# Five chunks of an input projection by token, turned by DMA, with the mixers' steps later

## The chip, the cores and the metric

One core of a Trainium2 chip runs the whole program. The metric is the device time of one execution in microseconds (us). TensorE (PE) multiplies matrices; PEld is its weight load. VectorE (DVE), ScalarE (ACT) and GpSimd (POOL) work on elements; SyncE (SP) issues most DMAs.

## The reference, cut to what matters

`x` is 256 tokens by 2048 channels, fp32. Two layers of a first block are followed by one layer of a second block. The change is in the second block's input projection and in what uses it:

```python
h = rms_norm(x, pre_mix_norm[l])
p = h @ w_in[l].astype(h.dtype)          # 2048 -> 5640
(q, k, v, z, b_gdn, a_gdn, lru_x, lru_gate, sgu_uv, sc_b, sc_c, sc_h) = _split(p, IN_SIZES)
y_a = gdn_mixer(q, k, v, z, b_gdn, a_gdn, ...)        # causal conv, SiLU, l2norm, chunked delta rule
y_b = rms_norm(rglru_mixer(lru_x, lru_gate, ...), grp_norm_w[l, 0])
y_c = rms_norm(sgu_mixer(sgu_uv, ...), grp_norm_w[l, 1])
y_d = rms_norm(short_conv_mixer(sc_b, sc_c, sc_h, ...), grp_norm_w[l, 2])
y = jnp.concatenate([y_a, y_b, y_c, y_d], axis=-1) @ w_out[l].astype(h.dtype)
x = x + rms_norm(y, post_mix_norm[l])
```

q, k, v and lru_x pass causal convolutions over the tokens, which the kernel makes with channels on the partitions and tokens along the free axis.

## The kernel before

**Weights.** All products are made from units of weights, 128x1024 fp32 (512 KB). SP loads a unit into the ring WS of 4 slots. ACT copies it to fp32r (WH, L859), DVE subtracts to get the low part (WL, L1480): the "split" of the unit. PE multiplies activations (XT, high and low part) with both, three products for each pair. A load waits until DVE has split the unit 4 places before (s_lo); ACT's copy of unit i waits until PE has finished unit i-4 (s_pe); PE waits for DVE's split of the unit.

**The projection.** The second block's input projection has 11 chunks of 512 columns, 8 units each: lru_x (units 0 to 7), lru_gate, q, k, v (32 to 39), z, sgu_v, sgu_u, sc_c, sc_h, sc_b. A chunk goes one of two ways. By channel (chunk_T2), the weights are the stationary operand and the output has channels on partitions; DVE evicts it from PSUM with one 128x1024 product with a row of scales (evac_scaled, L1490). By token (chunk_N), the activations are stationary and the output has tokens on partitions; ACT evicts it with two 128x512 activations (L1036). Only z, sgu_v and sgu_u are by token before.

**The steps.** Beside unit u each engine also does "step u" of the mixers: mixers2_pe, mixers2_act and mixers2_dve compare u with a table of numbers (LRU_CONV_AT, DECAY_AT, CONV_AT, ...), written out by hand. In step u DVE first evicts (if u ends a chunk by channel), then does its mixer work, then splits unit u+4; in the steps marked long the split comes first. ACT first splits unit u+4, then does its mixer work; in the last step of a chunk by token the eviction stands between the two. PE does its part behind the matmuls of unit u. Each engine works in program order, so a step that waits holds all behind it.

**The steps that the prediction speaks of.** LRU_CONV_AT to LRU_RMS_AT: convolution, gates, scan and rms of the LRU mixer; at LRU_SQ_AT ACT issues three DMAs for the SGU mixer, and at LRU_RMS_AT ACT takes a square root (L638) of a column sum of PE. GCUM_AT: a small product of PE that waits for that root. DECAY_AT, DECAY_T_AT, DECAY_EXP_AT, DECAY_MASK_AT: the decay matrices `dec` and `decT` (L1265 to L1280). CONV_AT: the three convolutions of q, k, v on DVE, four steps each: the first step is four TENSOR_SCALAR (L1180), each later one four SCALAR_TENSOR_TENSOR of 128x256 (L1186). SILU_AT: ACT's SiLU and square of q, then of k, (v: SiLU alone) (L703, L707). L2_AT: PE sums the squares, ACT takes the root, DVE the reciprocal; L2_ROW_AT: PE spreads it.

**Turning by DMA.** The first block's gated hidden chunks and the second block's FFN are already by token and turned: POOL takes the 16-bit halves of the words apart (L1757, two copies), SP issues four DMA transposes (L342) behind the weight load of a given unit, and POOL puts the halves together again (L1763, two copies). s_words and s_turned count these.

Of the kernel before, what the change touches and what calls it, by code (L numbers as in the profile page):

```python
# [122 lines left out]
KK_AT, K_TURN_AT, KQ_AT, P_TURN_AT = 42, 43, 44, 45
POWER_AT, PRODUCT_AT = [46 + 2 * r for r in range(5)], [47 + 2 * r for r in range(5)]
V_TURN_AT, GATED_AT, WU_AT = 52, (53, 55, 54), 57
STATE_AT, CHUNK_AT = (0, 61, 64, 67), (59, 62, 65, 68)
GDN_SQ_AT, GDN_RMS_AT, GDN_TURN_AT, Z_AT = 69, 70, 71, 50
SGU_GELU_AT, SGU_MEAN_AT, SGU_NORM_AT, SGU_U_AT, SGU_W_AT, SGU_MIX_AT, SGU_RMS_AT, SGU_TURN_AT = 56, 57, 60, 71, 69, 73, 74, 76
# [4 lines left out]
def build(nc, a, out, stop=None):  # L133
    with ExitStack() as ctx:  # L134
# [202 lines left out]

        def turn_planes(queue, planes):

            for w in range(2):  # L340
                for t in range(NT):
                    queue.dma_start_transpose(plane_chan[:, w, :, t * P:(t + 1) * P], planes[:, w, t, :]).then_inc(s_turned, 16)  # L342

        @block.sync
        def _(sp):
            def load(q, i, src, width, turn=None):

                sp.wait_ge(s_lo, 4 * q + i + 1)
# [87 lines left out]
            for l in range(DEPTH):  # L436
# [14 lines left out]
                with sp.Fori(1, 11) as j:  # L451
                    glu_loads(j, (22 * l + 2 * j - 1, plane_tok, 2))
# [1023 lines left out]
        def _(dve):  # L1476
# [229 lines left out]
            dve.memset(onec, 1.0)  # L1706
            for v in (qkv_pad[:, :, 0:3], sc_pad[:, :, 0:2], lru_pad[:, :, 0:3]):
# [587 lines left out]
```

## Time and profile before

| | |
|---|---|
| time, 3 runs | median 3277.83 us, 3277.53 to 3279.18 |
| time of the profiled execution | 3278.15 us |
| its span | 3276.4 us |
| PE busy | 3255.2 us, 99% of the span |
| DVE, ACT, POOL busy | 2041.8, 1634.3, 265.0 us |
| granted clock of PE | 0.999 of full speed |

The span counts from the first to the last instruction of the profiled execution. PE is busy in nearly all of it: the time is the sum of what PE does and the few places where it stands idle. The second block's input projection runs from about 2138 to 2457 us.

### The profile page before, as it was taken

How to read it: one execution, taken by the hardware profiler on the slowest of the kernel's cores; microseconds unless marked ns; L12 is line 12 of the kernel's file. 1: busy time of each engine (PE TensorE's matmuls, PEld its weight loads, DVE VectorE, ACT ScalarE, POOL GpSimd, SP SyncE). 2: the span in 40 equal slices, each digit the busy share in tenths (PEclk: the TensorE clock that was granted, in tenths of full speed). 3: DMA queues.
4: the chain of work that ended last, by engine and by line, in shares of the span. 5: the costliest groups of instructions: out<-in, count | busy, mean ns of one | idle time of the engine just before them, and what ended most of it. 6: DMA issues, size and time to landing. Idle time of an engine off the chain costs nothing. (4 is left out here: it accounts for less than half of the span.)

```text
span 3276.4 us, 43551 instructions
## 1 busy us (share of the span) xinstructions
PE 3255.2 (99%) x16179; PEld 2760.4 (84%) x16179; DVE 2041.8 (62%) x2449; ACT 1634.3 (50%) x2039; POOL 265.0 (8%) x180
## 2 busy tenths in 40 slices
PE   9999999999999999999999999999999999999999
PEld 8888888888888988888888888899898888888887
DVE  6876655555444787665555544477665777777544
ACT  5565544444443556554444444365544655555443
POOL 0000011111000000001111100000000122222000
PEclk9999999999999999999999999999999999999999
DMA  7645677777766664567777776645356677777664
GB/s 230 181 136 166 181 205 206 206 206 202 218 194 193 186 181 129 173 182 204 205 205 206 208 213 197 193 148 174 114 157 205 193 217 211 220 218 217 216 194 162
DMA packets 364799, 626.70 MB, mean 191 GB/s; under 512 B 117912, under 2 KB 120445, under 8 KB 364669
## 3 DMA queue, kind: packets, MB, share of 16 engines
q1 hardware_dynamic: 359693, 615.49, 63.8%
q10 hardware_dynamic: 4976, 9.44, 0.9%
q8 instruction: 87, 1.43, 0.2%
q14 instruction: 43, 0.35, 0.0%
HBM read 599.66 MB, written 2.10 MB: 184 GB/s over the span
## 5 line engine op out<-in xcount | busy, mean ns | idle before, releaser
L1480 DVE TENSOR_TENSOR WL<-WS,WH 128x1024 fp32r<-128x1024 f32 x1120 | 1427.6, 1279 | 1085.9 <-ACT WH L859 1085.1
L859 ACT ACTIVATE WH<-WS 128x1024 fp32r<-128x1024 f32 x1120 | 1186.2, 1061 | 1503.7 <-PE PS L2051 1472.2
L2051 PE MATMUL PS<-WH,XT 128*128 128x512 f32 x5952 | 1829.7, 391 | 0.5 <-ACT XT L874 0.5
L2051 PEld LDWEIGHTS PS<-WH,XT 128*128 128x128 f32 x5952 | 1116.8, 188 | 231.6 <-issue 1.1
L2051 PE MATMUL PS<-WL,XT 128*128 128x512 f32 x2976 | 1128.7, 389 | 0.0
L2051 PEld LDWEIGHTS PS<-WL,XT 128*128 128x128 f32 x2976 | 559.0, 188 | 114.5
L2051 PE MATMUL PS<-WH,HT 128*128 128x512 f32 x2112 | 567.8, 389 | 0.0
L2051 PEld LDWEIGHTS PS<-WH,HT 128*128 128x128 f32 x2112 | 396.3, 188 | 82.3 <-DVE WL L1480 0.2
L2051 PE MATMUL PS<-XT,WH 128*128 128x256 f32 x1792 | 337.0, 287 | 1.6 <-ACT XT L874 1.4
L2051 PE MATMUL PS<-WL,HT 128*128 128x512 f32 x1056 | 327.5, 389 | 0.0
L2051 PEld LDWEIGHTS PS<-XT,WH 128*128 128x128 f32 x1792 | 284.3, 193 | 3.5 <-ACT PR L907 1.5
L2051 PE MATMUL PS<-XT,WL 128*128 128x256 f32 x896 | 254.4, 284 | 0.0
L2051 PEld LDWEIGHTS PS<-WL,HT 128*128 128x128 f32 x1056 | 198.2, 188 | 41.3
L1748 POOL COPY T<-T 128x1024 uint16<-128x1024 uint16 x44 | 66.4, 1538 | 1533.0 <-DVE T L1154 1533.0
L2051 PEld LDWEIGHTS PS<-XT,WL 128*128 128x128 f32 x896 | 172.9, 193 | 0.1
L1757 POOL COPY SCR<-SCR 128x1024 uint16<-128x1024 uint16 x44 | 44.6, 1043 | 762.6 <-ACT SCR L808 762.6
L1596 DVE SCALAR_TENSOR_TENSOR SCR<-SCR,PR 128x256 f32<-128x256 f32 x240 | 101.3, 481 | 0.0
L2051 PE MATMUL PS<-SCR 128*128 128x256 f32 (+3 forms) x648 | 100.1, 300 | 0.5 <-DVE SCR L1335 0.5
L1763 POOL COPY T<-XL 128x1024 uint16<-128x1024 uint16 x44 | 77.6, 1810 | 247.6 <-DMA XL<-SCR 247.6
L1752 POOL COPY T<-XL 128x1024 uint16<-128x1024 uint16 x44 | 76.2, 1776 | 240.4 <-DMA XL<-T 240.4
L2051 PEld LDWEIGHTS PS<-SCR 128*128 128x128 f32 (+1 forms) x648 | 88.6, 191 | 7.7 <-DVE SCR L1335 0.9
L1428 DVE SCALAR_TENSOR_TENSOR T<-T,C 128x256 f32<-128x256 f32 x176 | 73.6, 483 | 9.4 <-ACT T L815 9.4
(275 smaller groups left out, 1183.8 us busy)
## 6 DMA issues: line engine op xcount, KB each, us to landing
WS<-in_w_in_dram SPq DMA_DIRECT2D x232, 512.0 KB, 3.7
WS<-in_w_gate_dram SPq DMA_DIRECT2D x176, 512.0 KB, 4.4
WS<-in_w_up_dram SPq DMA_DIRECT2D x176, 512.0 KB, 3.9
WS<-in_w_down_dram SPq DMA_DIRECT2D x176, 512.0 KB, 4.5
WS<-in_ffn_up_dram SPq DMA_DIRECT2D x176, 512.0 KB, 4.4
WS<-in_w_out_dram SPq DMA_DIRECT2D x96, 512.0 KB, 4.1
WS<-in_ffn_down_dram SPq DMA_DIRECT2D x88, 512.0 KB, 4.3
T<-in_g_post_mix_dram ACTq DMA_DIRECT2D x4, 512.0 KB, 5.9
```

The source lines that it names most:

```text
L859: act.activation(WH[:, i % RING, :], WS[:, i % RING, :], ACT.Copy).then_inc(s_hi, 1)
L1428: ins = dve.scalar_tensor_tensor(out=f3((T2, T3)[g])[:, n, :], in0=ffn_pad[:, n, k:k + S], scalar=conv_j[:, k, g, n:n + 1], in1=f3((T2, T3 ...
L1480: dve.tensor_tensor(WL[:, i % RING, :], WS[:, i % RING, :], WH[:, i % RING, :].bitcast(F32), ALU.subtract).then_inc(s_lo, 1)
L1596: dve.scalar_tensor_tensor(out=acc[:, n, :], in0=hpad[:, n, j:j + S], scalar=w, in1=acc[:, n, :], op0=ALU.mult, op1=ALU.add).then_inc(s_cv, 1)
L1748: ins = pool.tensor_copy(plane_tok[:, w, :, :], h_words[:, :, :, w])
L1752: ins = pool.tensor_copy(hT_words[:, :, :, w], plane_chan[:, w, :, :])
L1757: ins = pool.tensor_copy(ffn_planes[:, w, :, :], ffn_words[:, :, :, w])
L1763: ins = pool.tensor_copy(pad_words[:, :, :, w], plane_chan[:, w, :, :])
L2051: return pe.matmul(o, w, r, start=start, stop=stop, skip_group_check=True)
```

## The change

Five chunks (lru_x, lru_gate, q, k, v) are made by token. ACT evicts each into `in_tok`; POOL takes the halves apart (`in_planes`), SP issues four DMA transposes behind the weight load of unit 8k+17 (k is 0 for lru_x, 4 for v), and POOL puts them together at the place that the mixers read. The mixers wait for s_words in place of the eviction. The LRU steps stand 8 units later, the GDN steps 8 or 7, sgu_ws, SGU_MIX, SGU_RMS and SGU_TURN 5 or 3; the last steps (SC_*, *_SPLIT_AT) stay. The buffers in_tok, in_planes and in_chan lie where sc_b, sc_c and sc_pad are used later, so the edge of sc_pad is cleared in step 63.

```diff
-BY_TOKEN2 = ("z", "sgu_v", "sgu_u")
+TURNED2 = ("lru_x", "lru_gate", "q", "k", "v")
+BY_TOKEN2 = TURNED2 + ("z", "sgu_v", "sgu_u")
...
-CONV_AT, SILU_AT, L2_AT, L2_ROW_AT = (29, 34, 46), (33, 38, 50), (35, 40), (36, 41)
+CONV_AT, SILU_AT, L2_AT, L2_ROW_AT = (33, 41, 53), (37, 45, 57), (39, 47), (40, 48)
...
             for n, c in enumerate(IN2.values()):
-                chunk512(q + 2 * n, a["w_in_2"][0], slice(c, c + CHUNK))
+                turn = (W2 + 2 * (n - 2) + 1, in_planes, 1, in_chan) if 0 <= n - 2 < len(TURNED2) else None
+                chunk512(q + 2 * n, a["w_in_2"][0], slice(c, c + CHUNK), turn=turn)
...
                 if name in BY_TOKEN2:
                     product_done(q, 8 * c + 7)
+                    if c == 0:
+                        act.wait_ge(s_rinv, 2 * (2 * LB + 1))
+                    elif name in TURNED2:
+                        act.wait_ge(s_words, W2 + 2 * c - 1)
+                    dst = in_tok if name in TURNED2 else dst2[name]
                     for t in range(NT):
-                        ins = act.activation(dst2[name][:, t, :], PS[:, IN2_BASE[c] + t, :], ACT.Copy, scale=rinv[:, t:t + 1])
+                        ins = act.activation(dst[:, t, :], PS[:, IN2_BASE[c] + t, :], ACT.Copy, scale=rinv[:, t:t + 1])
...
+            if u == SC_EDGE_AT:
+                dve.wait_ge(s_words, WF)
+                dve.memset(sc_pad[:, :, 0:2], 0.0)
...
-                if u == 8:
-                    evac_scaled(2 * LB, q, 7, IN2_BASE[0], dst2["lru_x"])
...
+            for k, name in enumerate(TURNED2):
+                pool.wait_ge(s_freeN, NB + k + 1)
+                for w in range(2):
+                    ins = pool.tensor_copy(in_planes[:, w, :, :], in_words[:, :, :, w])
+                ins.then_inc(s_words, 1)
+                pool.wait_ge(s_turned, 64 * (11 * DEPTH + k + 1))
+                for w in range(2):
+                    ins = pool.tensor_copy(turned_words[name][:, :, :, w], in_chan[:, w, :, :])
+                ins.then_inc(s_words, 1)
```

DVE's order from the splits of units 27 and 28 on, before. L1265 to L1273 write dec, decT and what follows from them, L1278 masks both, L1180 and L1186 are the first steps of q's convolution.

```order
L1480 TENSOR_TENSOR WL<-WS,WH 128x1024 [waits s_hi] x2
L1265 TENSOR_SCALAR SCR<-PS,SM 128x128 [waits s2_eg,s2_gcum]
L1269 TENSOR_TENSOR SCR<-SCR,C 128x1024 [waits s2_dve_chain]
L1480 TENSOR_TENSOR WL<-WS,WH 128x1024 [waits s_hi]
L1267 TENSOR_SCALAR SCR<-PS,SM 128x128 [waits s2_eg,s2_gcum]
L1273 TENSOR_TENSOR SM<-PS,SM 64x8 x2
L1480 TENSOR_TENSOR WL<-WS,WH 128x1024 [waits s_hi] x2
L1278 TENSOR_TENSOR SCR<-SCR,C 128x1024 [waits s2_de] x2
L1280 TENSOR_TENSOR SM<-SM 128x8 [waits s2_fac2]
L1480 TENSOR_TENSOR WL<-WS,WH 128x1024 [waits s_hi]
L1180 TENSOR_SCALAR SCR<-SCR,PR 128x256 [waits s_freeT]
```

The same stretch of the changed kernel, from the splits of units 34 to 36 on (L1289 to L1297 are the decay, L1302 the masks, L1204 and L1210 the convolution, L1507 the split):

```order
L1507 TENSOR_TENSOR WL<-WS,WH 128x1024 [waits s_hi] x3
L1289 TENSOR_SCALAR SCR<-PS,SM 128x128 [waits s2_eg,s2_gcum]
L1293 TENSOR_TENSOR SCR<-SCR,C 128x1024 [waits s2_dve_chain]
L1204 TENSOR_SCALAR SCR<-SCR,PR 128x256 [waits s_words]
L1507 TENSOR_TENSOR WL<-WS,WH 128x1024 [waits s_hi]
L1291 TENSOR_SCALAR SCR<-PS,SM 128x128 [waits s2_eg,s2_gcum]
L1297 TENSOR_TENSOR SM<-PS,SM 64x8 x2
L1210 SCALAR_TENSOR_TENSOR SCR<-SCR,PR 128x256 [waits s2_qconv,s_words]
L1507 TENSOR_TENSOR WL<-WS,WH 128x1024 [waits s_hi]
L1302 TENSOR_TENSOR SCR<-SCR,C 128x1024 [waits s2_de] x2
L1304 TENSOR_TENSOR SM<-SM 128x8 [waits s2_fac2]
```

Before, the four steps of the convolution came behind the masks (steps 29 to 32 behind 28). Now its first step stands in the step of dec (33), the second in that of decT (34), the third in 35 (an L1210 and a split that repeat the rows above, ahead of L1302) and the fourth behind the masks in 36.

ACT's order in the changed kernel around the end of v's chunk (step 39): L878 is ACT's split, L1060 the new eviction, L733 the root of q's norm, for which DVE and then PE's L2_ROW step wait. Before, the root stood directly behind a split.

```order
L722 ACTIVATE SCR<-SCR 128x1024 [waits s2_qconv]
L726 ACTIVATE XL<-SCR 128x1024 [waits s2_cn,s2_qsilu]
L878 ACTIVATE WH<-WS 128x1024 [waits s_pe,s_stage2]
L1060 ACTIVATE SCR<-PS,SM 128x512 [waits s_pe]
L733 ACT_TABLE_LOAD [waits s2_g]
L733 ACTIVATE SM<-PS,SM 128x8 [waits s2_l2sum]
```

The eviction of a chunk has moved from DVE to ACT, in front of ACT's mixer work of that step.

SP's order in the changed kernel at the first turned chunk; before, it issued 88 weight loads with nothing between them.

```order
L365 DMA WS<-in_w_in_2_dram 128x2x512 [waits s_lo] x17
L365 DMA WS<-in_w_in_2_dram 128x2x512 [waits s_words,s_lo]
L353 DMA_TRANSPOSE SCR<-SCR 128x4x128 x4
L365 DMA WS<-in_w_in_2_dram 128x2x512 [waits s_lo] x7
```

Behind the load of unit 17, and of every eighth after it up to 49, four transposes now stand ahead of the next load.

## Rows read from the trace of the kernel before

**Rows 1.** The page: span, and PE's busy time with its share and instructions.

```profile
span 3276.4 us, 43551 instructions
...
PE 3255.2 (99%) x16179; PEld 2760.4 (84%) x16179; DVE 2041.8 (62%) x2449; ACT 1634.3 (50%) x2039; POOL 265.0 (8%) x180
```

**Rows 2.** Waits of PE, whole span: us in total, times, longest.

```profile
PE PS L2151 <- POOLq L1742: 6.1, 1, 6.1
PE PS L2151 <- DVE x L1562: 4.0, 5, 0.8
PE PS L2051 <- ACT XT L874: 1.9, 6, 1.1
PE PS L2051 <- DVE SCR L1335: 0.5, 1, 0.5
```

**Rows 3.** Two windows: busy us (count) of each engine, PE clock, DMA.

```profile
2426.00:2456.00 30.00, 30.00 (x252) 30.00 (x252) 22.28 (x33) 15.10 (x22) 0.00 (x0) 1.00 0.62 190
2480.00:2510.00 30.00, 30.00 (x134) 24.86 (x133) 15.65 (x13) 13.75 (x17) 0.00 (x0) 1.00 0.69 228
```

**Rows 4.** Timeline of PE: start, us, line, tiles, count. Steps LRU_SCAN, DECAY, unit 30, L2.

```profile
2197.47 0.40 PE L2051 MATMUL PS<-XT,WH 128*128 128x256 f32 x2
...
2224.14 1.95 PE L2051 MATMUL PS<-C,SM 128*128 128x128 f32 x16
2225.84 0.36 PE L2051 MATMUL PS<-XT,WH 128*128 128x256 f32 x1
...
2237.31 0.42 PE L2051 MATMUL PS<-XT,WH 128*128 128x256 f32 x2
...
2254.72 1.91 PE L2051 MATMUL PS<-C,XL 128*128 128x1 f32 x16
```

**Rows 5.** Timeline of DVE, steps 25 to 32 (split is L1480).

```profile
2227.90 2.16 DVE L1265 TENSOR_SCALAR SCR<-PS,SM 128x128 f32<-128x128 f32 x8
2231.24 1.22 DVE L1480 TENSOR_TENSOR WL<-WS,WH 128x1024 fp32r<-128x1024 f32 x1
2232.37 2.15 DVE L1267 TENSOR_SCALAR SCR<-PS,SM 128x128 f32<-128x128 f32 x8
2236.07 1.23 DVE L1480 TENSOR_TENSOR WL<-WS,WH 128x1024 fp32r<-128x1024 f32 x1
2238.34 2.35 DVE L1278 TENSOR_TENSOR SCR<-SCR,C 128x1024 f32<-128x1024 f32 x2
2241.83 1.14 DVE L1180 TENSOR_SCALAR SCR<-SCR,PR 128x256 f32<-128x256 f32 x4
2244.02 1.67 DVE L1186 SCALAR_TENSOR_TENSOR SCR<-SCR,PR 128x256 f32<-128x256 f32 x4
2250.70 1.67 DVE L1186 SCALAR_TENSOR_TENSOR SCR<-SCR,PR 128x256 f32<-128x256 f32 x4
```

**Rows 6.** Timeline of ACT: the LRU square, a late weight, root, q's square, an eviction.

```profile
2209.20 1.06 ACT L673 ACTIVATE T<-SCR 128x1024 f32<-128x1024 f32 x1 [0.75 <-DVE SCR L1251]
2217.45 1.06 ACT L859 ACTIVATE WH<-WS 128x1024 fp32r<-128x1024 f32 x1 [4.13 <-DMA WS<-in_w_in_dram]
2219.82 0.48 ACT L638 ACTIVATE XL<-PS,SM 128x256 f32<-128x256 f32 x1
...
2253.50 1.06 ACT L707 ACTIVATE XL<-SCR 128x1024 f32<-128x1024 f32 x1
...
2303.77 1.25 ACT L1036 ACTIVATE SCR<-PS,SM 128x512 f32<-128x512 f32 x2
```

**Rows 7.** Timeline of the second block's FFN: POOL, DVE and SP at turned chunks.

```profile
2631.34 4.62 POOL L1763 COPY T<-XL 128x1024 uint16<-128x1024 uint16 x2 [11.53 <-DMA XL<-SCR]
...
2632.86 1.88 DVE L1480 TENSOR_TENSOR WL<-WS,WH 128x1024 fp32r<-128x1024 f32 x1 [0.36 <-ACT WH L859]
...
2602.79 5.14 SPq L342 DMA_TRANSPOSE XL<-SCR  x4
```

**Rows 8.** Windows at the program's end: last figures PE clock, DMA share, GB/s.

```profile
3268.00:3272.00 4.00, 0.33 (x2) 0.00 (x0) 3.96 (x8) 0.98 (x3) 0.00 (x0) 1.00 0.65 262
3272.00:3276.00 4.00, 0.00 (x0) 0.00 (x0) 0.91 (x2) 0.00 (x0) 0.00 (x0) 0.54 0.68 262
```

More of the change, by code:

```diff
@@ L119 @@
 GATES_MM_AT, GATES_AT, GATES_DONE_AT = 9, 10, 12
-LRU_CONV_AT, LRU_MIX_AT, LRU_A_AT, LRU_SCAN_AT, LRU_SQ_AT, LRU_RMS_AT = 8, 13, 15, 17, 19, 22
-GCUM_AT, DECAY_AT, DECAY_T_AT, DECAY_EXP_AT, DECAY_MASK_AT = 24, 25, 26, 27, 28
-CONV_AT, SILU_AT, L2_AT, L2_ROW_AT = (29, 34, 46), (33, 38, 50), (35, 40), (36, 41)
[L123 to L128, printed above, removed]
+LRU_CONV_AT, LRU_MIX_AT, LRU_A_AT, LRU_SCAN_AT, LRU_SQ_AT, LRU_RMS_AT = 16, 21, 23, 25, 27, 30
+GCUM_AT, DECAY_AT, DECAY_T_AT, DECAY_EXP_AT, DECAY_MASK_AT = 32, 33, 34, 35, 36
+CONV_AT, SILU_AT, L2_AT, L2_ROW_AT = (33, 41, 53), (37, 45, 57), (39, 47), (40, 48)
+KK_AT, K_TURN_AT, KQ_AT, P_TURN_AT = 49, 50, 51, 52
+POWER_AT, PRODUCT_AT = [53 + 2 * r for r in range(5)], [54 + 2 * r for r in range(5)]
+V_TURN_AT, GATED_AT, WU_AT = 59, (60, 62, 61), 64
+STATE_AT, CHUNK_AT = (0, 68, 71, 74), (66, 69, 72, 75)
+GDN_SQ_AT, GDN_RMS_AT, GDN_TURN_AT, Z_AT = 76, 77, 78, 50
+SGU_GELU_AT, SGU_MEAN_AT, SGU_NORM_AT, SGU_U_AT, SGU_W_AT, SGU_MIX_AT, SGU_RMS_AT, SGU_TURN_AT = 56, 57, 60, 71, 74, 76, 77, 79
+SC_EDGE_AT = 63
 SC_MUL_AT, SC_CONV_AT, SC_OUT_AT, SC_SQ_AT, SC_RMS_AT, SC_SPLIT_AT = 80, 81, 87, 88, 90, 91
@@ L214, in build @@
         NF = NB + len(BY_TOKEN2)
-        WF = 22 * DEPTH
+        W2 = 22 * DEPTH
+        WF = W2 + 2 * len(TURNED2)
         qkv_pad = scr(0, 12, S + 3)
@@ L231, in build @@
         state = scr(21560, 4, P)
+        in_tok = scr(6180, NT, 512)
+        in_words = flat(in_tok).bitcast(U16).rearrange("p (t n w) -> p t n w", t=NT, w=2)
+        in_planes = scr(7204, 1024).bitcast(U16).rearrange("p (w t n) -> p w t n", w=2, t=NT)
+        in_chan = scr(8232, 1024).bitcast(U16).rearrange("p (w n s) -> p w n s", w=2, n=4)
+        words = lambda at, n, width: scr(at, n * width).bitcast(U16).rearrange("p (n s w) -> p n s w", n=n, w=2)
+        qkv_words = words(0, 12, S + 3)[:, :, 3:3 + S, :]
+        turned_words = dict(lru_x=words(9260, 4, S + 3)[:, :, 3:3 + S, :], lru_gate=words(10296, 4, S),
+                            q=qkv_words[:, 0:4], k=qkv_words[:, 4:8], v=qkv_words[:, 8:12])
         dst2 = dict(lru_x=lru_pad[:, :, 3:3 + S], lru_gate=lru_gate, q=qkv_pad[:, 0:4, 3:3 + S], k=qkv_pad[:, 4:8, 3:3 + S],
@@ L335, in build, with turn_planes @@
         block = ctx.enter_context(nc.Block())
-        def turn_planes(queue, planes):
+        def turn_planes(queue, planes, chan):
             for w in range(2):
                 for t in range(NT):
-                    queue.dma_start_transpose(plane_chan[:, w, :, t * P:(t + 1) * P], planes[:, w, t, :]).then_inc(s_turned, 16)
+                    queue.dma_start_transpose(chan[:, w, :, t * P:(t + 1) * P], planes[:, w, t, :]).then_inc(s_turned, 16)
         @block.sync
@@ L355, in load @@
                 if turn:
-                    turn_planes(sp, turn[1])
+                    turn_planes(sp, turn[1], turn[3])
             def chunk512(q, w, c, first=False, turn=None):
@@ L451, in _ @@
                 with sp.Fori(1, 11) as j:
-                    glu_loads(j, (22 * l + 2 * j - 1, plane_tok, 2))
+                    glu_loads(j, (22 * l + 2 * j - 1, plane_tok, 2, plane_chan))
                 q3 = q2 + U_UP // 4
@@ L473, in _ @@
             for j in range(1, 11):
-                ffn_loads(j, ((WF + 4 * j - 3, ffn_planes, 1), (WF + 4 * j - 1, ffn_planes, 1)))
+                ffn_loads(j, ((WF + 4 * j - 3, ffn_planes, 1, plane_chan), (WF + 4 * j - 1, ffn_planes, 1, plane_chan)))
             q += U_UP // 4
-            down_proj(q, a["ffn_down_2"][0], {0: (WF + 41, ffn_planes, 1), 2: (WF + 43, ffn_planes, 1)})
+            down_proj(q, a["ffn_down_2"][0], {0: (WF + 41, ffn_planes, 1, plane_chan), 2: (WF + 43, ffn_planes, 1, plane_chan)})
             for t, c0, c1 in STORES:
@@ L626, in in2_done, with in2_ready @@
             engine.wait_ge(s_freeN if name in BY_TOKEN2 else s_freeT, (NB if name in BY_TOKEN2 else TB) + same.index(name) + 1)
+        def in2_ready(engine, name):
+            if name in TURNED2:
+                engine.wait_ge(s_words, W2 + 2 * TURNED2.index(name) + 2)
+            else:
+                in2_done(engine, name)
         def mixers2_act(act, u):
@@ L668, in mixers2_act @@
                 act.activation(f3(T1), f3(T1), ACT.Sqrt, scale=-1.0).then_inc(s_lsq, 1)
-                in2_done(act, "lru_gate")
+                in2_ready(act, "lru_gate")
                 act.activation(lru_gate, lru_gate, ACT.Gelu_apprx_tanh).then_inc(s_lsq, 1)
@@ L1231, in mixers2_dve @@
                 k = u - LRU_CONV_AT
-                in2_done(dve, "lru_x")
+                in2_ready(dve, "lru_x")
                 causal_taps(dve, lru_xc, lru_pad, 0, 4, L_CW, L_CB, s_lc, 0, 4 * k, 4 * k + 4)
@@ L1283, in mixers2_dve @@
                 if 0 <= k < 4:
-                    in2_done(dve, "qkv"[g])
+                    in2_ready(dve, "qkv"[g])
                     causal_taps(dve, qkvT, qkv_pad, 4 * g, 12, GDN_CW, None, s_qc, 16 * g, 4 * k, 4 * k + 4)
@@ L1706, in _ @@
             dve.memset(onec, 1.0)
-            for v in (qkv_pad[:, :, 0:3], sc_pad[:, :, 0:2], lru_pad[:, :, 0:3]):
+            for v in (qkv_pad[:, :, 0:3], lru_pad[:, :, 0:3]):
                 dve.memset(v, 0.0)
@@ L1758, in _ @@
                 ins.then_inc(s_words, 1)
-                pool.wait_ge(s_turned, 64 * (11 * DEPTH + k + 1))
+                pool.wait_ge(s_turned, 64 * (11 * DEPTH + len(TURNED2) + k + 1))
                 if k:
@@ L2244, in _ @@
                 if name in BY_TOKEN2:
-                    chunk_N(q, 8 * c, base, beside)
+                    chunk_N(q, 8 * c, base, beside, x_ready(2 * LB) if c == 0 else None)
                 else:
```

2 lines of the change are left out of this document (1 added, 1 removed).

## The prediction

> **What bounds the kernel now.** I read the page first: PE is busy for 3255.2 of 3276.4 us [rows 1]. Then PE's waits: 12.8 us in all, and in the whole mixer stretch of the second block only one of 0.5 us [rows 2]. So time comes from two things: the pace of PE's matmuls, and the cover of DVE's and ACT's work, that is, how long ahead of PE a unit's split is ready. The windows give the pace. In 30 us PE does 252 matmuls of 256 columns, or 134 of 512 [rows 3]; without the two that overlap each edge that is 0.120 us and 0.227 us. A unit is 24 of the one or 12 of the other: 2.88 us by channel, 2.72 us by token.
>
> The timelines give the cover. Unit 30's split starts at 2236.07 and takes 1.23 [rows 5], so it ends at 2237.30; PE starts the unit with the second matmul of the row at 2237.31, at 2237.43 [rows 4]. The cover is 0.13 us. DVE works without a rest here because it had waited for the decay inputs until 2227.90. Any DVE work added between those two times stalls PE.
>
> **The change, part by part.**
>
> PE's pace. Forty units become 0.16 us shorter: -6.4 us; the first unit starts in another order, I take 0.1 back. **-6.3 us.** The trace's matmuls of 512 columns cost a little less than two of 256. The Trainium skill (TensorE: Matmul & The Clock Gate, Back-to-back issue gap) gives columns over 2.4 GHz plus about 2.5 ns; by that 480 fewer matmuls would save only 1.2 us (an estimate from the page), and the sum below would end 5 us higher. The rows say 13 ns for each matmul saved, in both forms in this very stretch of the program, so I give that rule no chance here.
>
> Evictions. DVE loses five of 128x1024 and ACT gains five pairs of 1.25 us [rows 6]. DVE's relief lies at units 8, 15, 23, 31 and 39. ACT has idle time, but in two places the pair is in a chain: at step 23 ahead of the LRU activations, and at steps 39 and 47 ahead of the root of the norms.
>
> Stall A, GCUM. From unit 17's start (the LRU_SCAN step, second matmul of the row at 2197.47, so 2197.59 [rows 4]) to ACT's square at 2209.20 [rows 6] are 11.6 us. With the square ACT issues three DMAs, and the weight load behind them arrives late: ACT waits 4.1 us, to 2217.45, and the root ends at 2219.82 + 0.48 = 2220.30, 11.1 us after the square [rows 6]. PE's GCUM product waits for the root. It stands 8 units behind the start of the SCAN unit: before, 8 x 2.88 = 23.0 us, above 22.7. Now 8 x 2.72 + 0.14 = 21.9 us, while the chain is 22.7 plus up to 1.25 for the eviction. **+1.6**, between 0.8 and 2.1.
>
> Stall B, unit 38. I count from PE's start of the decay product, before at 2224.14 [rows 4]. DVE starts dec 3.76 later (2227.90), and its split of the step starts 3.34 after that (2231.24); from 2232.37 to 2236.07, 3.70 us, it makes decT [rows 5]. Now a convolution step is put in each. The first takes 1.05 to the next start (1.14 less the overlap of 0.09 that following rows show), a later one 1.60 (1.67), a split 1.14 [rows 5]. So: 3.76 + 3.34 + 1.05 + 1.14 + 3.70 + 1.60 + 1.22 = 15.8 us until unit 38's split is done. PE: the product takes 1.70 (2224.14 to 2225.84 [rows 4]) and four units 10.88: ready for unit 38 at 12.6. **+3.2.**
>
> Stall C, L2 of q. DVE goes on: third convolution step, split, masks 2.35 [rows 5], fourth step. From 15.73: + 1.60 + 1.14 + 2.35 + 1.67 = 22.5. Before, the fourth step began at 2250.70 [rows 5], ended at 2252.37, and ACT's square ended at 2253.50 + 1.06 = 2254.56 [rows 6], 2.2 us later, just ahead of PE's sums at 2254.72 [rows 4]. Now the square ends at 24.7, and PE is ready at 15.8 + 2 x 2.72 = 21.3. **+3.4.** The old cover here was 0.2 us. Behind PE's wait nothing new goes late, since DVE's next splits are done meanwhile. The masks' inputs (ACT's exponentials, 1.1 us after decT) are hidden by the third convolution step.
>
> POOL. Each chunk adds two copies to take apart and two to put together. In the FFN a pair holds POOL for 4.62 us, and DVE's split beside it takes 1.88 in place of 1.23 [rows 7]: the two engines take turns. The pair's 4.62 us hold at least one DVE instruction of 1.2 us for each copy, which leaves some 1.2 us in which a copy runs alone; so long can one copy hold a DVE that has no rest. By the Trainium skill (SBUF — State Buffer, Who interferes with whom) a DVE instruction with two SBUF inputs and a GpSimd one that reads SBUF shut each other out for the whole instruction; the split is one, and the row agrees. In the stretch from A to C fall k's two packing copies, its two unpacking copies, and the end of q's: k's transposes are issued behind load 41, after unit 37's split, at about 9.4 of the count above; with 5.14 us of issue [rows 7] and some 1.5 us of landing k's unpacking starts at 16, amid stall C. Nil if all hit idle DVE, 6 x 1.2 = 7 us at most; I take half of the four copies' and a little: **+3.0.**
>
> SP. The transposes take SP 5.14 us [rows 7] between two weight loads. The next load is wanted one split later, and ring and cover are three units, 8.2 us, with the same pattern hidden in the FFN at the same pace. **0**; up to 3 us where the cover is already small.
>
> The rest. The roots at 39 and 47 stand 1.25 later than before behind the eviction; product and SGU steps now share step 57; GDN_TURN has one step more in front. Together 0 to 2.5, **+1.0**. The wait of 0.5 us [rows 2] came from SGU work that met the state steps; that pairing is gone: **-0.5**. The last moved step, 79, is four units ahead of the first split that reads it (83), and lengthens nothing.
>
> Sum: -6.3 + 1.6 + 3.2 + 3.4 + 3.0 + 1.0 - 0.5 = **+5.4 us**. The profiled execution took 3278.15 (span 3276.4 plus 1.75), so its successor 3283.55; the median stands 0.3 under it: **3283.3 us**, 0.17% more.
>
> **The rivals.** A measurement here tells about 0.2% from no change, 6.6 us.
>
> 1. *The backlog is smaller or hidden*: DVE starts the decay earlier, or POOL's copies all fall on idle time. For it: DVE was busy for only 22.3 of 30 us in the by-channel window [rows 3]. Against: 0.13 us of cover where it counts [rows 4, 5]. Without POOL and A: +0.8, 3279; without any stall -6.8, 3271. Chance 0.13, of which 0.04 lies beyond -0.2%.
>
> 2. *The other side: PE's clock falls in the gap ahead of the L2 sums.* B and C with POOL are stands of 3 to 6 us with 5 us of work between, where the longest of PE's waits outside the program's start was 0.8 us [rows 2]. At the end PE's last matmul falls into the window 3268 to 3272 at full clock, and in the next 4 us window the granted clock is 0.54, so it fell to the lower level, 1.2 GHz, about 4 us after PE's work [rows 8]. A stretch at half clock costs its length in work lost: 2.5 to 3.5 us for 5 to 7 us of low clock, an estimate from the end's 4 us. It decides if the gap passes 4 us: 3286. The skill's page on TensorE (What's actually happening) says that an idle stretch lowers the clock; the end of this trace agrees. Chance 0.17.
>
> 3. *Weights late or POOL in full*: the transposes delay the load behind stall A by 1 to 3 us, and all six copies hold DVE: +5.4 + 3 + 2, 3287 to 3289. For it: the 4.1 us that three DMAs of ACT cost one weight load [rows 6]. Chance 0.15.
>
> 4. *Forecast*: 3280.5 to 3286, chance 0.55, of which 0.40 within 0.2%.
>
> **How the numbers follow.** Faster 0.04 (rival 1's end). Same: 0.40 + 0.09 of rival 1 + 0.02 of rival 2 = 0.51. Slower: 0.15 + 0.15 + 0.15 = 0.45. The range leaves the two far ends out: 3277 to 3289.
>
> **What would show it.** Units of 2.72 us through unit 63; PE's waits in the stretch with 3 us on DVE's split near unit 38 and 3 to 6 on ACT's square ahead of the L2 sums (the squares' 128x1 matmuls), 1 to 2 on ACT's root; splits of DVE of 2 us beside POOL's copies. I am wrong if PE does not wait there (then 3271), if the granted clock dips, or if the largest wait is for a weight load.

## The result, and the profile after

The changed kernel takes 3286.86 us (median of 9 runs, 3286.19 to 3287.75), the kernel before 3277.83 (median of 9, 3277.32 to 3279.20). The ratio is 1.0027, with a 95% interval of 1.0017 to 1.0037: slower by 9.0 us. Forecast were 3283.3, or 5.4 us more; the range went from 3277 to 3289. The profiled execution took 3286.42 with a span of 3284.6 us.

PE's busy time on the page did not grow, though the span did by 8.2 us (before: [rows 1]):

```profile
span 3284.6 us, 42641 instructions
...
PE 3255.2 (99%) x15699; PEld 2737.7 (83%) x15699; DVE 2045.8 (62%) x2444; ACT 1638.8 (50%) x2050; POOL 289.4 (9%) x200
```

PE has 480 matmuls less. That 3255.2 stayed the same hides two things that cancel: the shorter units, and matmuls that ran at a lower clock. The waits of PE show the new idle time; L1507 is DVE's split, L726 the square of q, L657 the root of the LRU norm ([rows 2] has the same view of before; the rows left out lie outside the projection):

```profile
PE PS L2085 <- DVE WL L1507: 3.9, 4, 3.4
PE PS L2085 <- ACT XL L726: 3.2, 1, 3.2
...
PE PS L2085 <- ACT XL L657: 0.7, 1, 0.7
PE PS L1988 <- ACT SCR L747: 0.4, 1, 0.4
PE PS L2051 <- DVE SCR L1385: 0.3, 1, 0.3
```

Three rows are the forecast's stalls: 3.4 at unit 38 (B), 3.2 ahead of the L2 sums (C), 0.7 at GCUM (A). The timeline of PE from unit 38 on shows them, and what the forecast's sum did not have:

```profile
2256.05 0.39 PE L2085 MATMUL PS<-WH,XT 128*128 128x512 f32 x1
2259.84 0.50 PE L2085 MATMUL PS<-WH,XT 128*128 128x512 f32 x1 [3.40 <-DVE WL L1507]
2260.18 0.39 PE L2085 MATMUL PS<-WL,XT 128*128 128x512 f32 x1
...
2261.33 1.05 PE L2085 MATMUL PS<-WH,XT 128*128 128x512 f32 x2
2262.19 0.63 PE L2085 MATMUL PS<-WL,XT 128*128 128x512 f32 x1
...
2264.63 0.50 PE L2085 MATMUL PS<-WH,XT 128*128 128x512 f32 x1 [0.19 <-DVE WL L1507]
...
2270.83 3.34 PE L2085 MATMUL PS<-C,XL 128*128 128x1 f32 x16 [3.17 <-ACT XL L726]
2274.03 0.77 PE L2085 MATMUL PS<-WH,XT 128*128 128x512 f32 x1
```

From 2261.33 to 2262.19 two matmuls of 512 columns take 0.43 us each; at full speed one takes 0.227 [rows 3]. The 16 sums take 3.34 us, before 1.91 [rows 4]. The windows confirm it. Their columns are the window, its length, the busy time and count of PE, PEld, DVE, ACT and POOL, the granted clock of PE, the DMA share and GB/s:

```profile
2256.00:2260.00 4.00, 0.59 (x3) 0.17 (x3) 3.95 (x9) 3.24 (x5) 0.00 (x0) 1.00 0.83 192
2260.00:2264.00 4.00, 4.00 (x12) 3.00 (x12) 4.00 (x5) 1.30 (x2) 2.95 (x2) 0.60 0.44 131
2264.00:2268.00 4.00, 3.48 (x14) 2.17 (x12) 4.00 (x7) 0.00 (x0) 0.00 (x0) 0.97 0.47 131
2268.00:2271.00 3.00, 0.17 (x2) 0.20 (x2) 2.78 (x4) 2.43 (x3) 0.00 (x0) 1.00 0.11 14
2271.00:2278.00 7.00, 7.00 (x26) 6.19 (x26) 2.77 (x3) 4.28 (x6) 2.03 (x2) 0.51 0.68 222
2278.00:2282.00 4.00, 4.00 (x27) 3.61 (x26) 1.36 (x2) 1.06 (x1) 0.00 (x0) 1.00 0.45 132
```

The clock was at its lower level, 1.2 GHz, twice: for 3.4 us from 1.0 us behind the end of the wait at unit 38, and for 6.8 us from 0.2 us behind the end of the one at the sums. DVE is busy for all but 0.05 us of the first three windows: it is the engine that PE waits for. Its timeline there:

```profile
2241.54 1.23 DVE L1225 TENSOR_TENSOR SCR<-SCR,XL 128x1024 f32<-128x1024 f32 x1
2242.68 5.17 DVE L1507 TENSOR_TENSOR WL<-WS,WH 128x1024 fp32r<-128x1024 f32 x3
2247.77 2.15 DVE L1289 TENSOR_SCALAR SCR<-PS,SM 128x128 f32<-128x128 f32 x8
...
2258.57 1.22 DVE L1507 TENSOR_TENSOR WL<-WS,WH 128x1024 fp32r<-128x1024 f32 x1
2259.71 3.74 DVE L1210 SCALAR_TENSOR_TENSOR SCR<-SCR,PR 128x256 f32<-128x256 f32 x4
...
2266.85 1.66 DVE L1210 SCALAR_TENSOR_TENSOR SCR<-SCR,PR 128x256 f32<-128x256 f32 x4
```

and POOL's copies that lie beside it:

```profile
2241.88 3.76 POOL L1782 COPY SCR<-SCR 128x1024 uint16<-128x1024 uint16 x2 [4.92 <-ACT SCR L1060]
2260.28 2.95 POOL L1786 COPY SCR<-SCR 128x1024 uint16<-128x1024 uint16 x2 [14.64 <-DMA SCR<-SCR]
```

The three splits took 5.17 us beside the packing of k, and the convolution step took 3.74 beside its unpacking, against 1.66 for the same step with no copy beside it.

**The account.** From the start of unit 0 to that of unit 87 PE takes 315.80 us before (2138.11 to 2453.91) and 324.69 after (2137.50 to 2462.19): +8.9. Pace: -6.0 (measured in the last experiments). Recorded waits in the stretch: 8.4 in place of 0.5, +7.9. Each stop also costs some 0.15 to 0.27 us that its record lacks: from 2256.05 to 2259.84 are 3.79 us, 3.56 more than a matmul's 0.227 and not 3.40, and the first pair behind it stands 0.34 apart; seven stops more than before, about +1.5 (an estimate from these two distances). Half of the 10.2 us at low clock: +5.1. The sum is +8.5.

### The profile page after: what moved, and what is told of

The parts are those of the page before. It is cut to its first block, busy times and chain, and to the rows that moved or that the text cites. A ratio compares the mean times of both kernels' runs of the same rounds, so it can differ in the third digit from the quotient of the medians.

```text
span 3284.6 us, 42641 instructions
## 1 busy us (share of the span) xinstructions
PE 3255.2 (99%) x15699; PEld 2737.7 (83%) x15699; DVE 2045.8 (62%) x2444; ACT 1638.8 (50%) x2050; POOL 289.4 (9%) x200
## 4 chain that ended last, share of the span: by engine, by line
PE 96%; DVE 2%; ACT 1%; issue 0%; DMA 0%; SPq 0%; DVEq 0%; ACTq 0%
PE PS L2085 95%; PE PS L2185 1%; PE PS L1873 0%; DVE WL L1507 0%; DVE x L1589 0%; PE PS L1841 0%; DVE SCR L1569 0%; DMA WS<-in_w_in_dram 0%; DVE SCR L1210 0%; ACT XL L962 0%; PE PS L1884 0%; DMA ROWS<-in_conv_w_dram 0%; ACT XT L893 0%; PE PS L2011 0%; SPq L437 0%
## 5 line engine op out<-in xcount | busy, mean ns | idle before, releaser
L1507 DVE TENSOR_TENSOR WL<-WS,WH 128x1024 fp32r<-128x1024 f32 x1120 | 1431.8, 1282 | 1085.2 <-ACT WH L878 1084.4
L2085 PE MATMUL PS<-WH,XT 128*128 128x512 f32 x6272 | 1934.6, 392 | 4.6 <-DVE WL L1507 3.9
L878 ACT ACTIVATE WH<-WS 128x1024 fp32r<-128x1024 f32 x1120 | 1184.2, 1060 | 1502.8 <-PE PS L2085 1470.2
L2085 PEld LDWEIGHTS PS<-WH,XT 128*128 128x128 f32 x6272 | 1178.4, 188 | 251.5 <-DVE WL L1507 5.8
L2085 PE MATMUL PS<-WL,XT 128*128 128x512 f32 x3136 | 1192.5, 390 | 0.0
L2085 PEld LDWEIGHTS PS<-WL,XT 128*128 128x128 f32 x3136 | 589.7, 188 | 120.4
L2085 PE MATMUL PS<-XT,WH 128*128 128x256 f32 x1152 | 218.8, 287 | 1.4 <-ACT XT L893 1.1
L2085 PEld LDWEIGHTS PS<-XT,WH 128*128 128x128 f32 x1152 | 183.6, 193 | 2.7 <-ACT PR L926 1.4
L2085 PE MATMUL PS<-XT,WL 128*128 128x256 f32 x576 | 163.7, 284 | 0.0
L2085 PEld LDWEIGHTS PS<-XT,WL 128*128 128x128 f32 x576 | 111.4, 193 | 0.0
```

The costliest lines, as they stand in the source:

```text
L878: act.activation(WH[:, i % RING, :], WS[:, i % RING, :], ACT.Copy).then_inc(s_hi, 1)
L1507: dve.tensor_tensor(WL[:, i % RING, :], WS[:, i % RING, :], WH[:, i % RING, :].bitcast(F32), ALU.subtract).then_inc(s_lo, 1)
L2085: return pe.matmul(o, w, r, start=start, stop=stop, skip_group_check=True)
```

## The experiments

The kernel before took 3278.7 to 3278.8 us in the runs beside the experiments, 0.9 more than in the first ones. So the changed kernel was run once more, beside experiments 9 to 11:

> The changed kernel once more, beside runs of the others, as their base: the kernel before took 0.9 us more there than in its first runs, so this one should take 3287 to 3288.5, with the two waits of 3 us and the two stretches at half clock.

It took 3287.71 us (8 runs, 3285.18 to 3289.24; ratio 1.0026, 1.0015 to 1.0037), with both waits (3.40 and 3.14) and both low stretches; its wait at GCUM was 1.23. Of its second low stretch 0.5 us lay in the stop itself. The experiments are read against 3287.7 and 3278.7. The theory was: DVE's backlog stops PE twice, the stops lower PE's clock, and POOL's copies lengthen the backlog. Its rivals: POOL and the transposes are the cause by themselves, or late weights.

**1. q's convolution out of the decay steps.**

```diff
-CONV_AT, SILU_AT, L2_AT, L2_ROW_AT = (33, 41, 53), (37, 45, 57), (39, 47), (40, 48)
+CONV_AT, SILU_AT, L2_AT, L2_ROW_AT = (37, 41, 53), (41, 45, 57), (43, 47), (44, 48)
```

> The changed kernel with q's convolution, SiLU, L2 and L2_ROW at 37, 41, 43, 44 in place of 33, 37, 39, 40: no convolution step stands in a decay step any more. Theory (backlog of DVE, then PE's clock): two convolution steps of 1.05 and 1.60 us leave the count ahead of unit 38, so PE's wait there falls from 3.4 to below 1.8 us, that ahead of the L2 sums from 3.2 to about 1, the clock stays at 1.00 in both places, and the time is 3277 to 3281. Rival (POOL and the transposes are the cause): POOL holds DVE as before, the waits only move, 3284 to 3287.

3281.05 us (11 runs), at the upper edge of the range expected and 6.7 under the changed kernel. The waits of PE:

```profile
PE PS L2085 <- DVE WL L1507: 3.3, 4, 1.2
...
PE PS L2085 <- ACT XL L657: 1.2, 1, 1.2
PE PS L2085 <- ACT XL L726: 0.8, 1, 0.8
PE PS L2085 <- DVE SM L1316: 0.8, 1, 0.8
```

No wait is over 1.25 us, and the granted clock is 1.00 in every window of the stretch. The rival that puts it all on POOL falls: POOL's copies are all still there. But the backlog was only spread: two new waits of 1.19 and 0.66 stand at units 40 and 42, and DVE still has no rest:

```profile
2260.00:2270.00 10.00, 8.81 (x40) 6.93 (x38) 10.00 (x13) 4.34 (x5) 6.02 (x4) 1.00 0.64 206
```

**2. The steps alone.** The kernel before with the table of the changed one (all its lines, from LRU_CONV_AT to SGU_TURN_AT); the chunks stay by channel.

> The kernel before with the table of steps of the changed one and all five chunks by channel: no new eviction on ACT, no POOL work, no transposes, units of 2.88 us. Theory: the steps alone make the two waits, 2 to 3 us on the split of unit 38 and 3 us ahead of the L2 sums, and the clock falls at least after one of them: 3283 to 3286. Rival (turning makes the loss, the steps are free): no wait over 1 us, 3277 to 3279.

3286.8 us (9 runs; ratio 1.0026, 1.0016 to 1.0036): 0.8 over the expected range, and 8 us more than before without any turning. The waits at unit 38 and ahead of the sums and the low clock are there, though the second wait is 1.4 us where 3 were expected:

```profile
PE PS L2051 <- DVE WL L1480: 2.8, 1, 2.8
...
PE PS L2051 <- ACT XL L707: 1.4, 1, 1.4
```

```profile
2263.00:2267.00 4.00, 3.81 (x19) 3.81 (x20) 4.00 (x8) 1.66 (x2) 0.00 (x0) 0.57 0.50 137
2268.00:2273.00 5.00, 3.57 (x31) 3.40 (x30) 4.11 (x9) 3.14 (x4) 0.00 (x0) 1.00 0.35 100
2273.00:2277.00 4.00, 4.00 (x17) 3.42 (x17) 3.70 (x4) 2.42 (x3) 0.00 (x0) 0.59 0.95 321
```

So the table of steps alone is enough for the loss. Going by token in this table adds about 1 us net: it wins the 6 us of pace and loses 7 again. Of these 4.3 go to POOL's copies (experiment 5); that the rest goes to the shorter units, which give less cover, is inferred.

**3 and 4. Unused matmuls where PE stands idle.**

```diff
+FILL = (14, 20)
+            def fill(n):
+                for _ in range(n):
+                    mm(PS[:, 7, :], XT[:, 0, 0, 0:P], XT[:, 0, :, :].rearrange("p a b -> p (a b)"), True, True)
...
+                    if 8 * c + i == 39:
+                        fill(FILL[1])
                     mixers2_pe(pe, mm, 8 * c + i)
+                    if 8 * c + i == 37:
+                        fill(FILL[0])
```

> The changed kernel with matmuls of 512 columns that nothing uses, 14 behind unit 37 and 20 ahead of the L2 sums, 3.2 and 4.5 us of PE's work where it stands idle. Theory (the clock falls because PE stands idle): the granted clock stays at 1.00 through units 38 to 40 and the time falls by what ran at half clock behind the last wait, 3.2 us: 3282.5 to 3285; the time won at unit 38 (1.7 us) is lost again in a longer wait ahead of the L2 sums. Rival (the clock falls for another reason, or the idle time alone counts): no change or the fillers' cost, 3286.5 to 3289.

> As the first filler kernel, with 14 and 13 unused matmuls: the 20 were 1.5 us too long, since the time that the clock had hidden at unit 38 came back as a wait at unit 39. Theory (clock price 3.2 us behind the last wait): clock 1.00 throughout, 1.5 us under the first filler kernel and 3.2 under the changed one, 3283.5 to 3284.7. Rival (the fillers only take the place of waits): 3286 to 3287.

Both missed their range: 3286.22 (10 runs) and, with 14 and 13, 3285.98 (10 runs), 1.5 and 1.7 us under the changed kernel where 3.2 was expected. The times by themselves lie nearer to the rivals than to the theory, so the case for the clock rests on the traces. In the first the clock stayed at 1.00, and its mean was 0.999 in all ten executions (0.999 or more in the kernel before, 0.998 or less in the changed one):

```profile
2262.00:2268.00 6.00, 4.25 (x19) 3.19 (x18) 6.00 (x7) 0.08 (x1) 1.99 (x2) 1.00 0.46 148
2268.00:2273.00 5.00, 5.00 (x25) 4.15 (x23) 4.10 (x7) 3.66 (x4) 0.00 (x0) 1.00 0.32 92
2273.00:2280.00 7.00, 7.00 (x47) 6.35 (x47) 2.88 (x4) 4.12 (x6) 2.02 (x2) 1.00 0.68 212
```

but the fillers held PE too long: the square ended at 2270.40 + 1.06 and the sums began at 2272.79:

```profile
2268.26 4.70 PE L2086 MATMUL PS<-XT 128*128 128x512 f32 x20
2272.79 1.84 PE L2086 MATMUL PS<-C,XL 128*128 128x1 f32 x16
```

Without fillers the sums begin 0.14 us behind the square (2269.63 + 1.06, then 2270.83 above), so 1.2 us were lost. From PE's start of the projection to the V turn this kernel takes 216.2 us (2137.81 to 2354.02), the changed one in its second profile 218.2 (2138.00 to 2356.18): 2.0 less. With the 1.2 given back, less the 0.1 by which its wait at GCUM was shorter, the clock's price is about 3.1 us. That is an estimate from one profiled execution of each, and that of the filler kernel was its fastest; by the medians it is 1.5 + 1.2 = 2.7. It is not the whole 5.1, because at unit 38 the slow matmuls filled time in which PE would have waited anyway: the wait at unit 39 is 1.75 with fillers and 0.19 without.

The shorter filler let the sums begin 0.14 us behind the square again, which wins the 1.2, but its clock fell once more, for 3.4 us from 0.8 us behind the sums on, and that cost 1.7. A wait of 1.79 at unit 39 and one of 0.23 had come ahead of it:

```profile
2272.01 1.92 PE L2086 MATMUL PS<-C,XL 128*128 128x1 f32 x16 [0.23 <-ACT XL L727]
```

```profile
2274.00:2279.00 5.00, 5.00 (x20) 4.05 (x20) 1.62 (x3) 2.99 (x5) 2.02 (x2) 0.66 0.61 204
```

**5. POOL's copies cut to a few elements.**

```diff
-                    ins = pool.tensor_copy(in_planes[:, w, :, :], in_words[:, :, :, w])
+                    ins = pool.tensor_copy(in_planes[0:1, w, 0, 0:2], in_words[0:1, 0, 0:2, w])
...
-                    ins = pool.tensor_copy(turned_words[name][:, :, :, w], in_chan[:, w, :, :])
+                    ins = pool.tensor_copy(turned_words[name][0:1, 0, 0:2, w], in_chan[0:1, w, 0, 0:2])
```

> The changed kernel with POOL's twenty copies for the five chunks cut to a few elements each, so that the mixers get no data of these chunks (POOL clears the buffers once, in unit 8); the transposes are still issued and landed. Theory: POOL holds DVE for 4 to 5 us over the stretch, and its copies in units 33 to 40 lengthen both waits by 1 to 1.5 us: PE's waits in the stretch are 4 us shorter in all, 3281 to 3284 (lower if the clock then stays up). Rival (POOL costs what the forecast took at most, or nothing): 3279 or 3286 to 3287.

3283.43 us (10 runs), 4.3 under the changed kernel and in the range expected. DVE's same steps:

```profile
2242.68 1.23 DVE L1225 TENSOR_TENSOR SCR<-SCR,XL 128x1024 f32<-128x1024 f32 x1
2243.83 3.49 DVE L1507 TENSOR_TENSOR WL<-WS,WH 128x1024 fp32r<-128x1024 f32 x3
...
2259.77 1.67 DVE L1210 SCALAR_TENSOR_TENSOR SCR<-SCR,PR 128x256 f32<-128x256 f32 x4
...
2264.84 1.67 DVE L1210 SCALAR_TENSOR_TENSOR SCR<-SCR,PR 128x256 f32<-128x256 f32 x4
```

From the product behind the LRU norm to the end of q's convolution DVE takes 23.8 us, with the copies 27.0 (2241.54 to 2268.51): 3.1 us for POOL (3.6 without the 0.5 in which DVE could rest here). Of that 2.1 reached PE: its waits at GCUM, at unit 38 and ahead of the sums are 1.4, 3.0 and 1.6 here against 1.2, 3.4 and 3.1, where 4 us less was expected. Another 1.7 is the clock: the second low stretch is 3.4 us here, 6.8 there. So the time came out as expected, but in part for another reason. The splits went from 3.49 to 5.17 beside the copies, the convolution step from 1.67 to 3.74. The Trainium skill (SBUF — State Buffer, Who interferes with whom) has the rule that a DVE instruction with two SBUF inputs and a GpSimd one that reads SBUF lock each other out; the trace agrees.

**6 and 7. The SGU loads later,** in the changed kernel and on top of experiment 1.

```diff
+SGU_LOAD_AT = 49
...
-
+            if u == SGU_LOAD_AT:
                 act.dma_start(sgu_lnw, a["sgu_ln_w_2"].to_broadcast((P, 512))).then_inc(s_w2, 16)
```

> The changed kernel with the three SGU loads of ACT issued at step 49 in place of 27. Theory: load 34 is not held up any more (4.2 us of waiting for it on ACT), so the root of the LRU norm is in time: PE's wait at GCUM falls from 0.7-1.4 us to 0, the wait at unit 38 to about 2.9, that ahead of the L2 sums stays at 3 or more, and the clock still falls: 2 to 3 us under the changed kernel, 3284 to 3285.5. Rival (the late weight is the transposes' doing, or the backlog takes all that is won): the wait at GCUM stays, 3286.5 to 3288.

> The kernel with q later (3281.05) with the SGU loads at step 49 as well. Theory: its waits of 1.25 at GCUM and 1.2 at unit 38 go, since both come from the late weight; those at units 40 and 42 and around the L2 sums (1.2, 0.7, 0.9, 0.8 us) stay, since there DVE and POOL have no rest: 3277.5 to 3279. Rival (the loads matter only where DVE is late already): 3280 to 3281.5.

3284.98 us (10 runs, 3283.29 to 3287.04), 2.7 less, and 3278.77 (11 runs), 2.3 less than experiment 1: the size expected in both. ACT's wait for that weight fell:

```profile
2236.87 1.06 ACT L878 ACTIVATE WH<-WS 128x1024 fp32r<-128x1024 f32 x1 [4.17 <-DMA WS<-in_w_in_dram]
...
2234.71 1.07 ACT L879 ACTIVATE WH<-WS 128x1024 fp32r<-128x1024 f32 x1 [1.84 <-DMA WS<-in_w_in_dram]
```

The first row is the changed kernel, the second the one with the loads at 49. A later wait of 2.72 is gone, and so is PE's wait at GCUM: what the late weight costs here comes from ACT's loads, not from the transposes. The weight load right behind the four transposes takes 3.65 us from issue to landing without ACT's loads and 6.64 with them; in the kernel before, with ACT's loads and no transpose, four took 7.1 to 8.8. In the first kernel both big waits stay (2.98 and 3.18). The clock falls as before, the second time for 10.2 us; the profiled execution was the slowest of its ten, and 0.3 us under that of the changed kernel.

**8. The steps spread.** A table with more units between DVE's heavy steps: the decay steps stand two and three units apart in place of one, and q's convolution starts ahead of them.

```diff
+LRU_CONV_AT, LRU_MIX_AT, LRU_A_AT, LRU_SCAN_AT, LRU_SQ_AT, LRU_RMS_AT = 17, 23, 24, 26, 28, 32
+GCUM_AT, DECAY_AT, DECAY_T_AT, DECAY_EXP_AT, DECAY_MASK_AT = 35, 37, 40, 42, 42
+CONV_AT, SILU_AT, L2_AT, L2_ROW_AT = (32, 40, 53), (37, 44, 57), (40, 46), (43, 47)
+KK_AT, K_TURN_AT, KQ_AT, P_TURN_AT = 48, 49, 50, 51
...
+SGU_LOAD_AT = 51
```

> The changed kernel's chunks by token with another table: q's convolution at 32 and its SiLU at 37, ahead of the decay; GCUM, DECAY, DECAY_T, EXP and MASK at 35, 37, 40, 42, 42, each with units between; k's convolution at 40; the LRU steps 0 to 2 later; KK and all behind it one earlier; the SGU loads at 51. Theory (the turned form is worth its 6.3 us of pace once no step waits on a backlog): no wait over 0.6 us in the stretch, clock 1.00, 3271 to 3274, under the kernel before. Rival (POOL's copies hold DVE wherever its steps stand, or the transposes delay loads): waits of 3 us or more in all, 3276 to 3280.

3272.18 us (11 runs, 3272.06 to 3272.72); ratio to the kernel before 0.9979, 0.9970 to 0.9988. It beats both kernels: 6.6 us under before, 15.5 under the changed one. Behind its first matmul PE idles in the stretch for 0.13 us in one window and for 0.46 at one later step, and the clock is at 1.00:

```profile
2245.00:2260.00 15.00, 14.87 (x76) 12.46 (x75) 14.13 (x31) 8.70 (x10) 2.65 (x2) 1.00 0.61 168
2260.00:2275.00 15.00, 15.00 (x84) 12.99 (x83) 14.92 (x28) 14.11 (x17) 2.25 (x2) 1.00 0.62 190
```

**9 to 11. What the spread kernel's gain is made of:** by channel with its table; with the SGU loads back at step 28; with POOL's copies cut.

> The kernel before, all five chunks by channel, with the spread table and the SGU loads at 51. Theory (the spread table has no wait, so it wins only what the kernel before lost in its one wait of 0.5 us; the rest of the 6.6 us is the pace of the turned units): within 1 us of the kernel before, no wait over 0.6 us in the stretch, 3277.5 to 3279.5. Rival (the table is what wins): 3272 to 3275.

> The spread kernel (3272.18) with the SGU loads back at the LRU square, step 28 in place of 51. Theory (a late weight costs what exceeds the cover): ACT waits some 3 us more for one load, and since the root of the LRU norm and GCUM (32 and 35) and the splits at 33 to 37 have 0.2 to 1 us of cover, PE waits 2 to 3 us there: 3274 to 3275.5. Rival (with the steps spread it is hidden): 3272 to 3272.7.

> The spread kernel with POOL's twenty copies cut to a few elements each (the mixers get no data of these chunks). Theory (POOL costs only where DVE is what PE waits for): nothing is won here, 3271.7 to 3272.4, while the same cut won 4 us in the changed kernel. Rival (POOL costs in itself): 3268 to 3270.

By channel: 3277.75 us (11 runs; ratio 0.9998, 0.9989 to 1.0007), not told from the kernel before. So the table wins nothing by itself, and by token it wins 5.6 us, 6.0 with POOL's copies cut. That is the pace: 480 matmuls less at 13 ns each [rows 3] are 6.2. By the 2.5 ns for each matmul of the Trainium skill (TensorE: Matmul & The Clock Gate, Back-to-back issue gap) it would have been 1.2, an estimate from the page; the measurement decides against it.

Without POOL's copies: 3271.77 (10 runs), 0.4 less. The same copies that cost 3.1 us of DVE's time in the changed kernel, and 4.3 in the total with the clock, cost 0.4 where DVE has some rest. The theory held.

With the SGU loads at 28: 3278.43 (10 runs), 6.3 more than at 51, where 1.8 to 3.3 more was expected. One weight load, issued at 2230.52 just ahead of ACT's three, landed at 2236.00, and the next, issued at 2232.06 behind them, at 2240.75, 8.7 us later. ACT waited twice:

```profile
2236.02 1.06 ACT L879 ACTIVATE WH<-WS 128x1024 fp32r<-128x1024 f32 x1 [2.61 <-DMA WS<-in_w_in_dram]
2240.78 1.06 ACT L879 ACTIVATE WH<-WS 128x1024 fp32r<-128x1024 f32 x1 [3.69 <-DMA WS<-in_w_in_dram]
```

Its waits for weights there are 6.3 us in place of 2.6, the root of the LRU norm ends 3.6 later, and DVE, which waits for the root ahead of its next split, passes that on to PE. The two rows are DVE's reciprocal behind the root, with the loads at 51 and at 28:

```profile
2242.13 1.75 DVE L1225 RECIPROCAL XL<-XL 128x256 f32<-128x256 f32 x1 [1.78 <-ACT XL L658]
...
2245.76 1.75 DVE L1225 RECIPROCAL XL<-XL 128x256 f32<-128x256 f32 x1 [2.66 <-ACT XL L658]
```

PE stopped once, for 4.25 us until 2251.01. The clock fell during the stop and was low for 6.8 us, 5.8 of them with PE at work, worth 2.9:

```profile
2246.00:2251.00 5.00, 0.76 (x5) 0.57 (x3) 4.96 (x8) 2.63 (x4) 0.00 (x0) 0.90 0.04 11
2251.00:2257.00 6.00, 5.99 (x15) 4.74 (x15) 6.00 (x12) 0.40 (x1) 0.00 (x0) 0.52 0.65 176
```

The mechanism of the wait was the expected one. Its size was not (4.25 us where 2 to 3 were expected), and the expectation had again left out the clock.

## Why the prediction was right, and where it was wrong

The time fell into the range, and the direction was right: slower. The range was 12 us wide and took in no change at all, so this says little. The forecast of the size, +5.4, was 3.6 us short; 3286.86 lies above the band that the forecast gave itself (3280.5 to 3286, chance 0.55) between the 3286 of rival 2 and the 3287 of rival 3. Its likeliest outcome was "within 0.2%"; it came out at 0.27%. And one of its own signs of being wrong, "if the granted clock dips", came true.

- **Pace, -6.3.** Right: 5.6 to 6.0 measured.
- **Stall A, +1.6.** 0.7 in the first profile, 1.2 in the second, 1.1 to 1.5 in four of the experiments. The mechanism (the SGU loads, the late weight, the root) was right; moving the loads removed it.
- **Stall B, +3.2, and C, +3.4, with POOL, +3.0.** From the decay's first instruction to the end of unit 38's split DVE took 12.0 us (2247.77 to 2259.79), as forecast (15.8 less 3.76). It began 4.86 us behind PE's decay product (2242.91) where the forecast had 3.76, since POOL's copies had lengthened the three splits ahead of it; without the copies it was 3.76. POOL cost DVE 3.1. All stops together were forecast at 11.7 us (5.4 and the 6.3 of pace). Recorded were 7.9 and unrecorded some 1.5, and the slow matmuls at unit 38 hid 1.6 more: 11.0. The parts were near too: without POOL's copies B was 3.0, and C was 1.6 plus the 1.7 by which the low clock behind unit 38 had made PE late for it.
- **SP, 0.** Right: moving only the SGU loads ended PE's wait at GCUM. The transposes do make SP issue the next load later, and ACT still waits 1.84 us for it then, but PE does not.
- **The rest, +1.0 and -0.5.** The old wait of 0.5 went. V turn and GDN_TURN got 0.4 and 0.3. The forecast said that "behind PE's wait nothing new goes late". Behind the sums that held. Between the two stops unit 39 went late by 1.75 us, as the filler kernel shows; in the changed kernel the slow matmuls hid all but 0.19 of it.
- **The clock.** This is the step that failed. The sum took the clock at 1.00 throughout and left its fall to a rival with chance 0.17, which "decides if the gap passes 4 us". Waits of 3.40 and 3.17 were enough, and so was one of 2.8 in experiment 2. The 4 us were read off the program's end [rows 8], where PE does not come back; such a row shows a clock that falls some 4 us behind PE's last work, and not how short a stop brings it down. In the changed kernel it fell 4.4 us behind PE's last matmul ahead of unit 38, when PE had been back at work for 1.0 us. With the 2.7 to 3.1 us that the fillers showed, +5.4 becomes +8.1 to +8.5, against 9.0. The mechanism of rival 2 came on top of the forecast's stalls rather than in their place, so it belonged into the sum as a term once stalls of 3 us were forecast. That the stops bring the clock down is shown; the size of that term rests on the filler kernel, whose time missed what was expected of it.

**Open.** Why some executions have a low stretch of 3.4 us and others of 6.8 or more is not settled: for the same two waits the changed kernel shows 3.4 and 6.8, the one with later SGU loads 3.4 and 10.2. Nor is it settled which of its two small waits and the sums brought the clock down in the shorter filler, nor what the five new evictions on ACT cost, which no run took apart.

## What to carry to other kernels

Before a table of steps is moved, lay the work of each engine between two fixed points beside what PE does there; heavy steps in unit after unit turn a cover of 0.1 us into a stop, whatever the total load (DVE was 62% busy in both kernels). Price a forecast stop of PE of 3 us or more with half a low stretch of clock on top, less what the slow matmuls would have waited anyway, and count stops at 0.15 to 0.27 us above their record. And when a change makes PE's work shorter, what ran beside it has less cover: the same by-token form was +9.0 us in one table and -6.6 in another, and small loads of another queue, harmless where there is cover, cost 2.7 and 6.3 us here.

## What the runs showed of the hardware

Each stop of PE of 2.8 to 4.25 us went with 3.4 to 10.2 us at 1.2 GHz, and PE's matmuls of 512 columns then stood 0.43 us apart in place of 0.227. The clock fell 2.5 to 4.4 us behind PE's last matmul ahead of the stop: in some executions while PE still stood idle, in others up to 1.0 us after it was back. Six waits of 0.7 to 1.25 us within 43 us, in experiment 1, left the clock at 1.00, and so did one of 1.75 at unit 39 in the first filler kernel. Between lie three cases in which it fell, during the 16 sums of one column or 0.8 us behind them: with a wait of 1.43 us ahead of the sums (steps alone), of 1.61 (POOL's copies cut), and of 0.23, with one of 1.79 a unit earlier (shorter filler).

Of the kernels whose clock fell, five spread by 3.8 to 4.7 us from run to run, but the changed one spread by only 1.6 in its first nine runs, and the spread one with early SGU loads by 2.0. The kernels with no low stretch spread by 0.7 (the spread one) to 2.4, and by 3.0 where POOL's copies were cut from the spread kernel, nine of its ten runs within 0.5.

What delays a 512 KB weight load in these traces is ACT's three loads of 256 KB, and not the transposes. Right behind four transposes, but without ACT's loads, it took 3.65 us from issue to landing (experiment 6); with both it took 6.64 (issued 2230.21, landed 2236.84 in the changed kernel), and in the kernel before, with ACT's loads and no transpose, 7.1 to 8.8. In the spread kernel with early SGU loads it was 8.7.
